# Two up chunks multiplied ahead of the norm that feeds them, and corrected by mean and deviation afterwards

### What is the reference?

```python
def layer_norm(x, g, b, eps=1e-5):
    mu = jnp.mean(xf, -1, keepdims=True)
    var = jnp.mean(jnp.square(xf - mu), -1, keepdims=True)
    return ((xf - mu) * lax.rsqrt(var + eps)).astype(x.dtype) * g + b

# in each of DEPTH = 2 layers
x = layer_norm(DN_ALPHA * x + (1.0 + g1) * (ym @ w_out[l]), ln1_g[l], ln1_b[l])
h = x * (1.0 + sc2) + sh2
x = layer_norm(DN_ALPHA * x + (1.0 + g2) * conv_ffn(h, w_up[l], conv_w[l], conv_b[l], w_down[l]),
               ln2_g[l], ln2_b[l])

def conv_ffn(h, w_up, conv_w, conv_b, w_down):
    a = h @ w_up            # 1024 -> 2 * 2816
    a = lax.conv_general_dilated(a, conv_w[:, None, :], ...) + conv_b   # causal, width 3, per channel
    val, gate = jnp.split(a, 2, axis=-1)
    return (val * jax.nn.silu(gate)) @ w_down
```

### What does the change do?

TensorE multiplies the first two up chunks (m = 0, 1) by z = s * y, where y is the stream before its norm (`xa` after the residual) and s the per-channel scale `gh[:, 1, 0]`. The norm's mean and deviation are the same for all channels of a frame, so that W h = rstd * (W z) - (mean * rstd) * (sum of W s) + (sum of W b), with b the per-channel shift `gh[:, 1, 1]`. ScalarE makes the high part of z (`zh`) and VectorE its low part (`z_low`) inside the loop over the output chunks. VectorE also multiplies both weight chunks by s and by b (`weigh`) and adds their eight slices to one (`collect`), and TensorE sums these to columns. The eight slices of the raw product stand before, between and behind the steps of the norm on TensorE; the constants' matmuls go at this norm. The pair that is multiplied slice by slice as h comes is now m = 2, 3. ScalarE copies the two raw products out of PSUM, VectorE multiplies them by rstd and subtracts the mean's part, ScalarE adds the column as a bias, and the convolution of m = 0, 1 reads that copy. VectorE makes the low part of up chunk 4; the other low parts stay with GpSimd, some of them in another place in its order.

```diff
+        zh = tiles(scr_r[:, cv0:cv0 + KD * T], KD)
...
+        weighed = [carve(2 * KD * P, KF * T - 2048).rearrange("p (v k m) -> p v k m", v=2, k=KD),
+                   hm[:, 0:4, :].rearrange("p k t -> p (k t)").rearrange("p (v k m) -> p v k m", v=2, k=KD)]
+        columns = carve(4 * P, KD * T).rearrange("p (r v m) -> p r v m", r=2, v=2)
+        up_raw = tiles(carve(2 * T, hs0 + 4 * T), 2)
...
@@ -483,16 +502,23 @@
                     last = norm_sums(hm[:, late, :], 68, False, True)
                 last.then_inc(S["ln_stat"], 1)
 
-                def keep_awake(count):
-                    for _ in range(count):
-                        mm(banks[6][:, :].rearrange("p (o t) -> p o t", t=P), ones, ident.rearrange("p (o t) -> p o t", o=1).to_broadcast([P, NB, P]), start=True, stop=True)
-
-                keep_awake(1)
+            def keep_awake(count):
+                for _ in range(count):
+                    mm(banks[6][:, :].rearrange("p (o t) -> p o t", t=P), ones, ident.rearrange("p (o t) -> p o t", o=1).to_broadcast([P, NB, P]), start=True, stop=True)
+
+            def norm_spread(n):
+
                 for r in range(2):
                     pe.wait_ge(S["ln_rstd"], (n - 1) * 2 + (r + 1))
                     for b in range(NB):
                         last = spread(banks[r][:, b * P:(b + 1) * P], 12 + 4 * r + b, P)
                     last.then_inc(S["ln_bcast"], 1)
+
+            def norm_pause(n, late=None):
+
+                norm_stats(n, late)
+                keep_awake(1)
+                norm_spread(n)
                 keep_awake(2)
 
             pe.wait_ge(S["const_in"], 16)
@@ -506,7 +532,7 @@
                 pe.wait_ge(S["ln_sq"], k + 1)
                 last = mm(banks[5][:, :], ident, hm[:, k, :], start=(k == 0), stop=(k == KD - 1))
             last.then_inc(S["ln_accq"], 1)
-            norm_stats(1)
+            norm_pause(1)
             for l in range(L):
 
                 def project(p, part):
@@ -951,31 +977,67 @@
                         if n == start and m:
                             first.then_inc(S["chunk_used"], 1)
                     last.then_inc(S["resid_mm"], 1)
-                norm_stats(2 * l + 2, KD - 1)
-
-
                 up = l * NSPLIT + (FIRST_UP - FIRST_OUT)
                 pe.wait_ge(S["w_lo"], up + 2)
                 pe.wait_ge(S["up_conv"], l * (2 * KF) + 2)
-                pair = [parts(l, FIRST_UP + r) for r in range(2)]
-                for k in range(KD):
-                    pe.wait_ge(S["h_lo_odd" if k % 2 else "h_lo"], l * (KD // 2) + k // 2 + 1)
-                    for r, (w_hi, w_lo) in enumerate(pair):
-                        first, last = thrice(banks[2 + r][:, :], w_hi[:, k, :], w_lo[:, k, :], ym_r[:, k, :],
-                                             hm_r[:, k, :], k == 0, k == KD - 1)
+                pe.wait_ge(S["resid"], (2 * l) * KD + 5)
+                raw_pair = [parts(l, FIRST_UP + r) for r in range(2)]
+
+                def raw_slice(k):
+
+                    pe.wait_ge(S["raw_step"], l * NRAW + RAW[f"z{k}"])
+                    for r, (w_hi, w_lo) in enumerate(raw_pair):
+                        first, last = thrice(banks[2 + r][:, :], w_hi[:, k, :], w_lo[:, k, :], zh[:, k, :],
+                                             z_low_tile(k), k == 0, k == KD - 1)
                         if k == 0 and r == 0:
                             first.then_inc(S["chunk_used"], 1)
                         if k == KD - 1:
                             last.then_inc(S["up_mm"], 1)
-                for m in range(2, 2 * KF):
+
+                raw_slice(0)
+                raw_slice(1)
+                norm_stats(2 * l + 2, KD - 1)
+                raw_slice(2)
+                raw_slice(3)
+                raw_slice(4)
+                norm_spread(2 * l + 2)
+                raw_slice(5)
+                raw_slice(6)
+                pe.wait_ge(S["raw_step"], l * NRAW + RAW["sum1"])
+                for v in range(2):
+                    for r in range(2):
+                        mm(banks[7][:, 72 + 2 * v + r:73 + 2 * v + r], columns[:, r, v, :], ones[:, 0:1],
+                           start=True, stop=True)
+                raw_slice(7)
+
+                pe.wait_ge(S["w_lo"], up + 4)
+                pe.wait_ge(S["up_conv"], l * (2 * KF) + 4)
+                pe.wait_ge(S["resid"], (2 * l) * KD + KD)
+                pair = [parts(l, FIRST_UP + 2 + r) for r in range(2)]
+                for k in range(KD):
+                    pe.wait_ge(S["h_lo_odd" if k % 2 else "h_lo"], l * (KD // 2) + k // 2 + 1)
+                    for r, (w_hi, w_lo) in enumerate(pair):
+                        first, last = thrice(banks[4 + r][:, :], w_hi[:, k, :], w_lo[:, k, :], ym_r[:, k, :],
+                                             hm_r[:, k, :], k == 0, k == KD - 1)
+                        if k == 0 and r == 0:
+                            first.then_inc(S["chunk_used"], 2)
+                        if k == KD - 1:
+                            last.then_inc(S["up_mm"], 1)
+                for m in range(4, 2 * KF):
                     w_hi, w_lo = parts(l, FIRST_UP + m)
-                    pe.wait_ge(S["w_lo"], up + m + 1)
-                    pe.wait_ge(S["up_conv"], l * (2 * KF) + m + 1)
+                    if m == 4:
+                        pe.wait_ge(S["raw_step"], l * NRAW + RAW["low"])
+                    else:
+                        pe.wait_ge(S["w_lo"], up + m + 1)
+                    if m < 6:
+                        pe.wait_ge(S["h_hi"], l * KD + 5)
+                    else:
+                        pe.wait_ge(S["up_conv"], l * (2 * KF) + m + 1)
                     for k in range(KD):
                         first, last = thrice(banks[2 + m % 4][:, :], w_hi[:, k, :], w_lo[:, k, :], ym_r[:, k, :],
                                              hm_r[:, k, :], k == 0, k == KD - 1)
                         if k == 0:
-                            first.then_inc(S["chunk_used"], 2 if m == 2 else 1)
+                            first.then_inc(S["chunk_used"], 2 if m == 4 else 1)
                     last.then_inc(S["up_mm"], 1)
 
 
@@ -1004,7 +1066,7 @@
                     last.then_inc(S["resid_mm"], 1)
                 pe.wait_ge(S["resid"], (2 * l + 1) * KD + 1)
                 mm(banks[7][:, 63:64], ones, ones[:, 0:1], start=True, stop=True).then_inc(S["chunk_used"], TAIL - 1)
-                norm_stats(2 * l + 3, DOWN_DONE[-1])
+                norm_pause(2 * l + 3, DOWN_DONE[-1])
 
 
         @block.vector
@@ -1589,9 +1651,38 @@
                                         c_f("b_ada")[:, l * MOD_L + 16:l * MOD_L + 24], ALU.add))
                 ch.post(V.tensor_scalar(g1p[:, :], g1p[:, :], 1.0, None, ALU.add))
                 modulated(l, 1)
+
+                def z_low(k):
+                    v.wait_ge(S["ln_sq"], (2 * l + 1) * KD + k + 1)
+                    V.scalar_tensor_tensor(z_low_tile(k), xa[:, k, :], gh[:, 1, 0, k:k + 1], zh[:, k, :].bitcast(F32),
+                                           ALU.mult, ALU.subtract).then_inc(S["raw_step"], 1)
+
+                def weigh(r):
+                    n = FIRST_UP + r
+                    v.wait_ge(landed[slot(l, n)], landings(l, n))
+                    if r == 1:
+                        v.wait_ge(S["w_lo"], l * NSPLIT + 8)
+                    for x in range(2):
+                        ins = V.tensor_tensor(weighed[r][:, x, :, :], ring[:, slot(l, n), :].rearrange("p (k m) -> p k m", m=P),
+                                              gh[:, 1, x, :].rearrange("p (k o) -> p k o", o=1).to_broadcast([P, KD, P]), ALU.mult)
+                    ins.then_inc(S["raw_step"], 1)
+
+                def collect(r):
+                    v.wait_ge(S["raw_step"], l * NRAW + RAW[f"weighed{r}"])
+                    a = weighed[r]
+                    ch.link(V.tensor_tensor(a[:, :, 0:4, :], a[:, :, 0:4, :], a[:, :, 4:8, :], ALU.add))
+                    ch.link(V.tensor_tensor(a[:, :, 0:2, :], a[:, :, 0:2, :], a[:, :, 2:4, :], ALU.add))
+                    V.tensor_tensor(columns[:, r, :, :], a[:, :, 0, :], a[:, :, 1, :], ALU.add).then_inc(S["raw_step"], 1)
+
                 for m in range(KD):
                     residual(2 * l, m, m, banks[OUT_BANK[m % 4]][:, :], g1p)
                     sum_x(2 * l, m, range(KD))
+                    z_low(m)
+                    if m == 5:
+                        weigh(0)
+                        weigh(1)
+                    if m == 6:
+                        collect(0)
                 V.memset(small[:, 90:91], 0.0).then_inc(S["mixers_done"], 1)
 
                 def h_low(k):
@@ -1600,7 +1691,25 @@
                     V.tensor_tensor(hm_r[:, k, :], hm[:, k, :], ym_r[:, k, :].bitcast(F32), ALU.subtract)\
                         .then_inc(S["h_lo"], 1)
 
-                norm(2 * l + 2, h_low)
+                norm_var(2 * l + 2)
+                norm_rstd(2 * l + 2)
+                collect(1)
```

(67 more changed lines are left out.)

### What does the profiler show before the change?

One profiled execution on the slowest core, in us unless ns is written; L12 is line 12 of the kernel. 1 busy time (PEld: TensorE's weight loads), 2 busy tenths in 40 slices (PEclk: granted clock), 3 DMA queues, 4 the chain that ended last, 5 costly groups with the idle time before them and its releaser, 6 DMA issues.

```text
span 1429.9 us, 17219 instructions
## 1 busy us (share of the span) xinstructions
PE 1358.1 (95%) x6876; PEld 1013.5 (71%) x6876; DVE 772.3 (54%) x1366; ACT 505.8 (35%) x762; POOL 537.4 (38%) x325
## 2 busy tenths in 40 slices
PE   6999999999999999899899999999999999989987
PEld 3445676787888888688665577677788888868865
DVE  5985778646676676432468655664533333321135
ACT  2523225335333333332242422343543333333222
POOL 0630100575444444344346110056544444434431
PEclk9998999999999999999999999999999999999998
DMA  9356732032565555454224441102133333222311
GB/s 382 148 118 163 174 124 90 16 103 90 181 200 190 186 184 179 160 182 156 106 64 118 85 81 30 45 16 88 59 89 103 89 92 100 89 73 90 102 59 59
DMA packets 64799, 166.78 MB, mean 117 GB/s; under 512 B 14288, under 2 KB 26960, under 8 KB 64208
## 3 DMA queue, kind: packets, MB, share of 16 engines
q1 hardware_dynamic: 64720, 165.68, 38.1%
HBM read 160.04 MB, written 5.62 MB: 116 GB/s over the span
## 4 chain that ended last, share of the span: by engine, by line
PE 79%; DVE 14%; issue 3%; DMA 2%; POOL 1%; ACT 1%; SPq 1%; ACTq 0%; POOLq 0%
PE bank L449 19%; PE bank L451 19%; PE bank L450 19%; PE bank L530 6%; PE bank L524 3%; PE bank L555 2%; PE bank L464 2%; PE bank L469 1%; DVE scr L1237 1%; DVE xa L1044 1%; PE bank L683 1%; DVE xa L1038 1%; DMA s_w<-scr 1%; PE bank L458 1%; PE bank L692 1%
## 5 line engine op out<-in xcount | busy, mean ns | idle before, releaser
L2083 POOL TENSOR_TENSOR ring_r<-ring,scr_r 128x1024 fp32r<-128x1024 f32 x148 | 360.2, 2435 | 442.0 <-ACT scr_r L1950 272.8
L449 PE MATMUL bank<-ym_r,scr_r 128*128 128x512 f32 x704 | 280.2, 398 | 5.1 <-DVE hm_r L1600 4.1
L451 PE MATMUL bank<-hm_r,scr_r 128*128 128x512 f32 x704 | 279.4, 397 | 0.0
L450 PE MATMUL bank<-ym_r,ring_r 128*128 128x512 f32 x704 | 276.7, 393 | 0.0
L449 PE MATMUL bank<-scr_r 128*128 128x512 f32 x480 | 197.2, 411 | 28.7 <-issue 14.2
L450 PE MATMUL bank<-scr_r,ring_r 128*128 128x512 f32 x480 | 191.3, 399 | 0.0
L1616 DVE SCALAR_TENSOR_TENSOR scr<-bank,pb,scr 128x511 f32<-128x511 f32 x88 | 66.0, 750 | 211.9 <-ACT scr L1943 211.8
L530 PE MATMUL bank<-hm,ring 128*128 128x512 f32 x352 | 171.7, 630 | 0.0
L1099 DVE SCALAR_TENSOR_TENSOR ada<-ada,silu_c 128x1024 f32<-128x1024 f32 x80 | 134.2, 1680 | 50.5 <-DMA ada<-in_w_ada 50.5
L449 PEld LDWEIGHTS bank<-ym_r,scr_r 128*128 128x128 f32 x704 | 132.3, 188 | 38.7 <-issue 5.7
L451 PEld LDWEIGHTS bank<-hm_r,scr_r 128*128 128x128 f32 x704 | 132.3, 188 | 33.0
(11 more groups left out here) (332 smaller groups left out, 1791.2 us busy)
## 6 DMA issues: line engine op xcount, KB each, us to landing
ring<-in_w_up SPq DMA_DIRECT2D x88, 512.0 KB, 3.7
ada<-in_w_ada SPq DMA_DIRECT2D x80, 512.0 KB, 3.7
ring<-in_w_down SPq DMA_DIRECT2D x44, 512.0 KB, 3.6
ring<-in_w_in SPq DMA_DIRECT2D x34, 512.0 KB, 4.5
scr<-in_w_ada SPq DMA_DIRECT2D x16, 512.0 KB, 14.5
ring<-in_w_out SPq DMA_DIRECT2D x16, 512.0 KB, 4.2
pa<-in_par_a SPq DMA_DIRECT2D x2, 2144.5 KB, 12.9
xa<-in_x SPq DMA_DIRECT2D x1, 2048.0 KB, 8.3
```

Of the source, the lines that this page charges most:

```text
L449: first = mm(dst, w_hi, x_hi, start=start, stop=False)
L450: mm(dst, w_lo, x_hi, start=False, stop=False)
L451: return first, mm(dst, w_hi, x_lo, start=False, stop=stop)
L2083: G.tensor_tensor(ring_r[:, at, :], ring[:, at, :], high[:, at, :].bitcast(F32), ALU.subtract)\
```

### What were the times without the change?

| | |
|---|---|
| time, median of 3 executions | 1433.19 us (1425.14 to 1433.74) |
| the profiled execution's own time | 1431.97 us |
| its span in the trace | 1429.9 us |
| TensorE (PE) busy | 1358.1 us, 95% of the span |
| VectorE (DVE) busy | 772.3 us, 54% |
| ScalarE (ACT) busy | 505.8 us, 35% |
| GpSimd (POOL) busy | 537.4 us, 38% |
| mean granted TensorE clock | 0.965 of full speed |
| chain that ended last | PE 79%, DVE 14%, issue 3%, DMA 2% |

### Did it help?

Change in run time: +0.85%.

The changed kernel takes 1443.53 us (median of 5, 1439.07 to 1443.98) against 1432.46 us for the kernel before in the same comparison: a ratio of 1.0085, with a 95% interval of 1.0052 to 1.0117. It is slower by 0.9%. The span of its profiled execution is 1440.1 us.

A forecast was written before the change was run, and what follows sets the result against it. TensorE was taken to bound the kernel; 5.5 us gained a layer less perhaps 1 us of corrections gives 4.5, 9 us in all, off 1433: about 1425 us, between 1417 and 1434.

The forecast's parts named there:

- The gain of TensorE: In the pause before the up product, h comes about 5.5 us later, yet chunks 2, 3 end 5.5 us sooner a layer.
- VectorE's work ahead of the last residual: z, four products of 1024 columns and a reduction precede the last residual on VectorE; h was put about 5.5 us later.
- The way to the other side: If VectorE's new work takes double beside GpSimd, the norm comes 6 us later still, each layer loses 3 us: 1439 us.
- Full clock in the pause: TensorE's raw slices run at full clock, 0.231 us a matmul: two (2.8 us) before the sums, three (4.2 us) before the spreading.
- The corrections near chunk 6: Corrections, extra copies and later splitting of weight chunks cost perhaps 1 us a layer near chunk 6.

### Why was the prediction wrong?

The change made the kernel 0.9% slower (1443.53 against 1432.46 us), where a gain of about 9 us was forecast, with 1417 to 1434 us as its range. The main cause: VectorE's new work (the low part of z, the weighing of two weight chunks, the adding of their slices) stands in its queue ahead of the last residual, partly blocked by GpSimd, and carries that residual, the last slice of the norm's input, 10.2 us later, and the norm with it. With the weighing and adding cut to 8 of 128 columns alone the kernel took 1428.38 us, as much as the kernel before (ratio 0.9995). With the low part of z cut to 8 of 512 frames as well, and some loads of the first layer begun later so that they no longer hold up the weights, it took 1421.16 us (ratio 0.9939). A smaller part, by an estimate below, is TensorE's low clock in the pause.

**The gain of TensorE: borne out, in part by luck.** The prediction said that 11.1 us of up matmuls move ahead of the norm's end, that the norm then ends about 5.5 us later, and that roughly 5.5 us a layer are left, 4.5 after corrections. With most of VectorE's extra work cut and those loads begun later, the first use of the deviation came 5.3 us later than before (1015.92 against 1013.83, with the traces 3.23 us apart at the first residual), and each layer was 5.5 us shorter. In that kernel the three raw slices behind the norm's sums (raw slices are the moved up matmuls, six to a slice) took 5.8 us at a granted clock of 0.70, where 4.2 were put; that the delay came out all the same is in part luck, as the first use followed the start of the spreading after 1.1 us instead of 2.0. It leaves out most of the weighed columns, so it shows what TensorE's order can gain, not a time that the change itself reached.

**VectorE's work ahead of the last residual: mis-sized, the step that failed.** The prediction knew of this work, and still put the norm only 5.5 us later, about the delay that TensorE's order alone makes; VectorE's queue had no term in that sum. In the second layer the last residual came 10.2 us later, the sums 9.7 us later where 2.8 were put, and the first use of the deviation 14.1 us later (1034.79 against 1013.83 + 6.88 = 1020.71, with 6.88 us between the traces). The sum of the second layer follows: 14.1 us of delay less 11.1 us of matmuls moved ahead is 3.0 us, and the layer lost 3.4. Two terms make up the residual's delay. The weighing and the adding put 6.8 + 5.4 us in front of it, and cutting them gave back 5.5 and 6.0 us a layer. Of the two it was the weighing that became short: the adding, on a sixteenth of its columns, still took 5.9 us beside GpSimd. The low part of z took 1.8 to 2.4 us in five of eight slices instead of the 0.75 it takes alone, and cutting it gave back 2.8 and 3.0. The weighing also held GpSimd, whose low part of a weight chunk TensorE awaited for 4.35 us.

**The way to the other side: named and given too little weight.** The prediction's one sentence on it had the mechanism, VectorE's new work at double length beside GpSimd, a norm 6 us later still, and 3 us lost a layer: 1439 us. The mechanism is what the chip did, and 1443.53 us were measured. The sizes were not these: low parts of z took up to three times as long while the first weighing, with GpSimd idle, was not longer at all; the second layer lost 3.4 us by a norm 14.1 us later, and the first lost 7.5, over half of it at a load queue. The row for it was already in the trace of before: VectorE additions of one size had taken 1.01 and 2.00 us near GpSimd's work. In the changed kernel it was frequent: low parts of z took up to 2.44 us with GpSimd running and 0.75 us with it idle. The residual, with an operand in PSUM, kept its 0.74 us. The Trainium skill, "SBUF — State Buffer", section "SBUF: two separate sides", states that VectorE operations with two SBUF inputs and GpSimd operations that read SBUF exclude each other on a shared port for a whole instruction. The trace agrees: with VectorE's work cut, an addition of 32 columns took 2.27 us and one of 64 columns 0.21 us; the longer one ended as GpSimd's instruction did (1005.28 and 1005.23).

**Full clock in the pause: wrong.** The prediction put the raw slices at 0.231 us a matmul. Those ahead of the spreading ran at 0.43 in the second layer, with the granted clock at 0.51 and 0.52, that is at 1.2 GHz, behind a wait of 4.35 us and again behind the sums of one column. Ahead of the sums this did not decide the result: with TensorE kept running through that wait the slices ahead of the sums ran at 1.00, those behind them at 0.59, and the time was no better (ratio 1.0108, 1.0077 to 1.0139), since TensorE then waited 1.9 us for the last residual. Behind the sums it has a price, as an estimate: the 18 matmuls of the three slices there took 1033.70 - 1026.67 = 7.0 us, 2.9 more than 18 x 0.231 = 4.2, and the spreading of mean and deviation follows right behind them. Those 2.9 us are part of the 14.1. With the adding of the first chunk's slices moved behind the deviation and TensorE kept running, a layer was 4.0 to 4.2 us shorter than in the changed kernel (ratio 1.0036); no run parts these two edits.

**The corrections near chunk 6: too small in the first layer.** The prediction allowed 1 us a layer for copies, corrections and later splitting. In the first layer TensorE stood 2.6 us at chunk 7 and then ran at clock 0.64 for 4.8 us, because weight loads stood in the queue behind tiles of the next modulation that the late VectorE had not yet freed. With those tiles' loads begun two chunks later the first layer was 4.2 us shorter (ratio 1.0047). The second layer has no such tiles, and no such wait.

What stays open: how much the low clock behind the sums costs by itself, as no run changed it alone. Full clock stood there throughout in one case, in the first layer of the kernel with the adding moved and TensorE kept running: the 18 matmuls took 4.3 us at 1.00. The first use of the deviation came no sooner for it, 48.15 us behind the first residual against 48.20 in that kernel's second layer with the clock at 0.70, because in the first layer VectorE's moved adding ended last.

### What carries over to other kernels?

Work moved into a pause needs its inputs made by other engines, and those have their own queue; if that queue also holds the operation that ends the pause, the pause grows. Price the new work at the length it has beside the engine it collides with, put it behind the operation that others wait for, and move only what then still fits. After that look at what the late engine frees: here it held a buffer, the buffer held a load queue, and a second wait arose some 47 us behind the late residual.

### What did the runs show of the hardware?

The size of a VectorE operation can tell little of its time: with two SBUF operands beside GpSimd, 32 columns took 2.27 us and 512 columns 2.42, against 0.21 for 64 columns and 0.75 for 512 alone. And TensorE's clock fell without any wait: in the second layer of the kernel with VectorE's work cut it had run at 1.00 up to the norm's sums, did those 32 matmuls of one column each with no idle time, and the next 18 matmuls of 512 columns ran at a granted clock of 0.70, a mean over its two levels of 1.2 and 2.4 GHz. It does not always fall so: in the first layer of the kernel with the adding moved, the same sums, also without idle time, were followed by 18 matmuls at 1.00.

The windows of the kernel with VectorE's work cut, behind the sums (first) and ahead of them:

```profile
1009.20:1014.80 5.60, 5.60 (x18) 4.45 (x18) 2.85 (x10) 0.75 (x2) 1.69 (x1) 0.70 0.00 0
1002.80:1005.50 2.70, 2.70 (x13) 2.20 (x12) 2.63 (x5) 0.00 (x0) 2.43 (x2) 1.00 0.48 138
```
